# Attention of a decoder layer: the prompt's two key heads side by side, and for the samples one choice of blocks, two sequences side by side and a third page buffer

**Trace summary.** The page is one execution under the profiler, slowest core; times in us unless marked ns, Lnnn a source line. Parts: engine busy times, 40 slices in busy tenths (PEclk is TensorE's granted clock), DMA queues, the critical chain, the costliest instruction groups (busy, mean ns, idle before and its releaser), DMA issues. The chain is left out here.

```text
span 2589.1 us, 36882 instructions
## 1 busy us (share of the span) xinstructions
PE 2270.0 (88%) x11591; PEld 1972.4 (76%) x11591; DVE 1774.5 (69%) x4106; ACT 764.7 (30%) x1366; POOL 720.6 (28%) x653
## 2 busy tenths in 40 slices
PE   7984699887668899999589969999999999999989
PEld 5453589554458898998478858888899999999968
DVE  6834300665332206999989969999988988988852
ACT  2031111332113222333145423333332332332331
POOL 1320220200112233444134422222333333333302
PEclk9987798688788899999789989999999999999989
DMA  5115532500222114444076667777888888888620
GB/s 206 12 32 119 166 118 77 165 1 6 81 82 86 53 58 149 148 144 133 31 246 203 188 202 280 290 293 289 313 308 312 287 282 310 287 283 310 243 95 37
DMA packets 194122, 448.24 MB, mean 173 GB/s; under 512 B 26401, under 2 KB 109602, under 8 KB 184610
## 3 DMA queue, kind: packets, MB, share of 16 engines
q1 hardware_dynamic: 140082, 222.74, 26.3%
q0 software_dynamic: 44288, 156.92, 18.1%
q10 hardware_dynamic: 9648, 67.24, 6.5%
HBM read 394.07 MB, written 54.80 MB: 173 GB/s over the span
## 5 line engine op out<-in xcount | busy, mean ns | idle before, releaser
L2469 PE MATMUL e_ps<-w_hi,v_hi 128*128 128x448 f32 x1024 | 378.1, 369 | 25.6 <-DVE w_lo L2363 15.3
L2469 PE MATMUL e_ps<-w_lo,v_hi 128*128 128x448 f32 x1024 | 376.6, 368 | 0.0
L2469 PE MATMUL e_ps<-w_hi,v_lo 128*128 128x448 f32 x1024 | 376.3, 367 | 0.0
L2469 PEld LDWEIGHTS e_ps<-w_hi,v_hi 128*128 128x128 f32 x1024 | 193.8, 189 | 47.3 <-issue 24.1
L2469 PEld LDWEIGHTS e_ps<-w_hi,v_lo 128*128 128x128 f32 x1024 | 193.9, 189 | 16.0
L2469 PEld LDWEIGHTS e_ps<-w_lo,v_hi 128*128 128x128 f32 x1024 | 193.9, 189 | 15.7
L1449 PE MATMUL e_ps<-x_hi,u_hi 128*128 128x448 f32 x512 | 187.8, 367 | 17.6 <-DVE u_lo L2298 17.6
L1449 PE MATMUL e_ps<-x_lo,u_hi 128*128 128x448 f32 x512 | 187.5, 366 | 0.0
L1449 PE MATMUL e_ps<-x_hi,u_lo 128*128 128x448 f32 x512 | 187.4, 366 | 0.0
L2202 ACT ACTIVATE v_hi<-v_raw 128x512 fp32r<-128x512 f32 x256 | 157.2, 623 | 67.0 <-PE e_ps L2469 61.0
L2302 DVE TENSOR_TENSOR v_lo<-v_raw,v_hi 128x512 fp32r<-128x512 f32 x256 | 174.6, 684 | 0.2
(11 more groups left out here) (489 smaller groups left out, 5176.7 us busy)
## 6 DMA issues: line engine op xcount, KB each, us to landing
v_raw<-in_v_tab ACTq DMA_DIRECT2D x62, 1024.0 KB, 7.3
u_raw<-in_u_tab SPq DMA_DIRECT2D x64, 512.0 KB, 6.0
gate_scr<-gate_stage SPq DMA_DIRECT2D x14, 2048.0 KB, 9.3
mixT<-gate_scr SPq DMA_DIRECT2D x32, 896.0 KB, 6.1
r_u_raw<-in_u_tab SPq DMA_DIRECT2D x50, 512.0 KB, 3.9
gelu_scr<-mixT SPq DMA_DIRECT2D x32, 448.0 KB, 2.7
acts_and_rows<-gelu_scr SPq DMA_DIRECT2D x16, 896.0 KB, 7.2
m_w_raw<-in_w_mix SPq DMA_DIRECT2D x24, 512.0 KB, 3.6
```

The lines of the kernel that those rows point to most:

```text
L2469: mm = nc.tensor.matmul(ps[:, 4 + c % 4, 0:TD], as_r(v[:, c % 4, e]), as_r(w[:, b, e]), start=(e == 0 and n == 0), stop=(e == EG - 1 and n ...
```

**Timings so far.**

| what | us |
|---|---|
| median of 3 timed runs (2603.43 to 2611.04) | 2604.42 |
| the profiled execution | 2590.85 |
| its span, first to last instruction | 2589.1 |
| glu stage, 247.1 to 297.2 | 50.1 |
| prompt attention, 464.1 to 624.6 | 160.5 |
| sample attention, 624.6 to 788.1 | 163.5 |
| the rest behind the attention, 788.1 to 2589.0 | 1800.9 |

**Reference program.**

```python
def nsa_block(q, qpos, gates, kc, vc, kc_end, ks_bt, vs_bt, kw, vw, kwpos, n_sel):
    s = jnp.einsum('bqgrd,bcgd->bqgrc', qg, kc.astype(f32))
    p_cmp = masked_softmax(s, cmask)
    o_cmp = jnp.einsum('bqgrc,bcgd->bqgrd', p_cmp, vc.astype(f32))
    ...
    imp = imp.reshape(bsz, nq, N_KV, ns, CMP_PER_SEL).sum(axis=-1)
    score = jnp.where(future, NEG, jnp.where(forced, imp + FORCE_BONUS, imp))
    _, sel = lax.top_k(score, n_sel)
    ...
    o_sel = jnp.einsum('bqgrk,bqgkd->bqgrd', masked_softmax(s, smask), v_sel)
    ...
    o_win = jnp.einsum('bqgrk,bkgd->bqgrd', masked_softmax(s, wmask), vw.astype(f32))
    o = g[:, :, 0] * o_cmp + g[:, :, 1] * o_sel + g[:, :, 2] * o_win
```

**Patch.** Three things change, and one load moves.

**Prompt.** A unit is now a query head and a branch, with both key heads in it: 12 units in place of 24. The products of the two key heads alternate, one in the upper and one in the lower half of the array's rows (scores) or columns (values). The scores of a unit come in three groups (`PA_GROUPS`: tile 3; tiles 2 and 0; tile 1), each in one of two PSUM buffers of two banks, one bank for each key head. An operation of VectorE covers both heads. The scaling of tile 3 goes from VectorE to ScalarE. Transposes and copies are still made head by head. The second pair of buffers for probabilities lies in `qk` and `U`, so ScalarE first waits until the new rows in `qk` have been stored (`rows_stored`).

**Samples.** The products with compressed and new keys, the softmax over the compressed keys and the choice of blocks are made once for all four pairs, ahead of the loop. The products of the two sequences of a pair alternate (64 output partitions each). In `values` the transposed probabilities of one sequence (64 columns) are stationary and the 128 value columns move; the output is turned by one more transpose (`turn`). Pair 2 has a third page buffer, laid over `hT`, `qk` and `U`; its pages are asked for when the stage starts. The small tables are loaded during the prompt.

**The load of the input into `hT`** moves from the glu stage to the end of the samples, since pair 2's pages lie there.

```diff
@@ glu_stage, compress_stage
             sp.dma_start(w[:], k.d["w_glu"]).then_inc(ld, 16)
-            sp.dma_start(k.hT[:], k.d["xT"]).then_inc(k.x_loaded, 16)
...
-            sp.wait_ge(k.x_loaded, 16)
@@ prompt_attention_stage
+PA_GROUPS = (((3, 0),), ((2, 0), (0, 384)), ((1, 0),))
...
-        units = [(r, g, br) for r in range(REP) for g in range(2) for br in (CMP, SEL, WIN)]
+        units = [(r, br) for r in range(REP) for br in (CMP, SEL, WIN)]
...
+            load_tables(sp, k)
...
+            for n, (r, br) in enumerate(units):
+                exponentials(n, 0)
+                if br != CMP:
+                    exponentials(n, 1)
+                if n:
+                    evac(n - 1, 0)
+                if br != CMP:
+                    exponentials(n, 2)
+                    scale(n)
+                if n and units[n - 1][1] != CMP:
+                    evac(n - 1, 1)
...
+                for i, at in PA_GROUPS[j]:
+                    d = sp_[:, :, at + P * i:at + P * i + P]
+                    v.go(nc.vector.tensor_tensor(d, d, causal[:].unsqueeze(1).to_broadcast([P, 2, P]), ALU.add))
+                v.wait()
+                for i, at in PA_GROUPS[j]:
+                    v.go(nc.vector.tensor_reduce(mx[:, b, :, MX_AT[i]:MX_AT[i] + 1], sp_[:, :, at:at + P * (i + 1)], AX.X, ALU.max))
...
+                scores(n, 0)
+                if br != CMP:
+                    scores(n, 1)
+                if n:
+                    evac(n - 1, 0)
+                if br != CMP:
+                    scores(n, 2)
+                scale(n)
+                if n and units[n - 1][1] != CMP:
+                    evac(n - 1, 1)
...
+                    for i, at in PA_GROUPS[j]:
+                        for g in range(2):
+                            mm = nc.tensor.matmul(s_ps[:, x % 2, g, at:at + P * (i + 1)], k.qT[half[g], r, P * i:P * i + P],
+                                                  kT[half[g], 0:P * (i + 1)], start=True, stop=True)
@@ sample_attention_stage
+        third = [tiles(hT[:, 0:4096]), tiles(rows[:, 0:3072]), tiles(free[:, 0:1024])]
...
+            sp.wait_ge(k.rows_stored, k.n_rows)
+            for s in range(2):
+                sp.dma_start(third_win_k[:, s], k.d["win_kT"][4 + s]).then_inc(third_win_got, 16)
+            gather_pages(sp, third[0], k.d["sel_pool"], k.pages, 64, third_got[0])
...
+            sp.wait_ge(pv, 1)
+            window_rows(sp, k, 3, 0)
+            gather_pages(sp, k.sel_pages[0][:, 0:16], k.d["sel_pool"], k.pages, 96, k.sel_got[0][0])
+            sp.wait_ge(pv, 3)
+            sp.dma_start(k.hT[:], k.d["xT"]).then_inc(k.x_loaded, 16)
+            sp.wait_ge(k.x_loaded, 16)
...
+            for half in range(2):
+                for p in range(PAIRS):
+                    v.go(V.max(top[:, half, p], sc[:, half, p]))
...
+                for n in range(23):
+                    for s in range(2):
+                        blk = n - 1
+                        a = ptc[0:127, p, rows_of(s)] if n == 0 else pt[0:64 if blk >= 20 else P, blk, rows_of(s)]
...
+                        mm = nc.tensor.matmul(ps[rows_of(s), OUT_BANK, 0:P], a, val, start=(n == 0), stop=(n == 22))
...
+            for p in range(PAIRS):
+                if p + 1 < PAIRS:
+                    scores(p + 1)
+                if p:
+                    turn(p - 1)
+                transposes(p)
+                values(p)
```

More of the change, by code:

```diff
@@ L1008, in _ @@
+            evac(N - 1, 0)
+            evac(N - 1, 1)
+            output(REP - 1)
         @block.vector
@@ L1136, in values @@
                 mm.then_inc(pv_done, 1)
-            for n in range(N + 2):
-                if n < N:
-                    scores(n)
-                if 1 <= n <= N:
-                    transposes(n - 1)
+            for n, (r, br) in enumerate(units):
+                scores(n, 0)
+                if br != CMP:
+                    scores(n, 1)
+                if n:
+                    transposes(n - 1, 0)
+                if br != CMP:
+                    scores(n, 2)
                 if n >= 2:
@@ L1144, in _, with sample_tables @@
                     values(n - 2)
+                if n and units[n - 1][1] != CMP:
+                    transposes(n - 1, 1)
+            transposes(N - 1, 0)
+            values(N - 2)
+            transposes(N - 1, 1)
+            values(N - 1)
 NKEYS = PAST + 64
 NSEL = 33
+def sample_tables(k, sb):
+    t = Shared()
+    t.same, t.mine = sb("same_query", [P, P]), sb("my_head", [P, 8])
+    t.newm, t.winm, t.force = sb("new_mask", [P, PAIRS, 64]), sb("win_mask", [P, 8]), sb("force_row", [P, NSEL])
+    t.pick = k.hT[:].rearrange("p i t -> p (i t)")[0:64, 4096:4608].rearrange("p (a n) -> p a n", a=PAIRS)
+    t.loaded = k.sem("sa_ld")
+    return t
@@ L1151, in sample_attention_stage, with load_tables @@
+def load_tables(sp, k):
+    t = k.tables
+    for dst, src in ((t.same[:], "same"), (t.pick, "pick"), (t.mine[:], "mine"), (t.newm[:], "new_mask"),
+                     (t.winm[:], "win_mask"), (t.force[:], "force")):
+        sp.dma_start(dst, k.d[src]).then_inc(t.loaded, 16)
 def sample_attention_stage(nc, k):
@@ new lines, in values, with turn @@
+                mm.then_inc(pv, 1)
+            def turn(p):
+                pe.wait_ge(o_copied, p + 1)
+                nc.tensor.transpose(ps[:, OUT_BANK, 256:384], osb, k.ident[:]).then_inc(o_turned, 1)
+            pe.wait_ge(q_ready, 2)
+            pe.wait_ge(tab.loaded, 96)
+            for p in range(PAIRS):
+                for s in range(2):
+                    mm = nc.tensor.matmul(ps[rows_of(s), T_BANK, P * p:P * p + 127], q[:, 2 * p + s, :], k.kcT[:, 2 * p + s, 0:127],
+                                          start=True, stop=True)
@@ new lines, in _ @@
+            mm.then_inc(g_mm, 1)
+            scores(0)
+            pe.wait_ge(pn, 1)
+            nc.tensor.matmul(ps[:, T_BANK, :], tab.same[:], pc.rearrange("p a n -> p (a n)"), start=True, stop=True).then_inc(imp, 1)
+            pe.wait_ge(c_sc, 1)
+            pe.wait_ge(new_read, 1)
+            for p in range(PAIRS):
+                mm = nc.tensor.transpose(ps[:, T_BANK + 1, P * p:P * p + P], pc[:, p], k.ident[:])
+            mm.then_inc(c_td, 1)
+            for p in range(PAIRS):
+                if p + 1 < PAIRS:
+                    scores(p + 1)
+                if p:
+                    turn(p - 1)
+                transposes(p)
+                values(p)
@@ L1424 @@
+            turn(PAIRS - 1)
 F32R = mybir.dt.float32r
```

679 lines of the change are left out of this document (349 added, 330 removed).

**Forecast.** Bounds: in the prompt a softmax chain run 24 times, in the samples page waits, in glu SP's full queue. Gains 3.5 (glu) + 37 (prompt) + 64 (samples) = 104.5; 2604.42 - 104.5 = 2500 us, range 2484 to 2532.

**After the run.** Change in run time: -4.6%.

The changed kernel takes 2485.5 us in the median of 4 runs (2477.9 to 2492.4), the kernel before 2603.9 us (4 runs, 2600.4 to 2611.0): a ratio of 0.954, 95% interval 0.950 to 0.958, 118 us less. The forecast was 2500, range 2484 to 2532: the time lies 14.5 us under the forecast and 1.5 us inside the lower end of the range.

The account below looks back on a forecast made before the run.

Parts of the forecast that it names:

- Samples, 64 forecast: Sample stage: its path shrinks from 161.9 to 92.3 us, 69.6 less, reduced to a gain of 64 (range 50 to 70).
- The 5 us put on top: Samples: 5 us taken off the 69.6 us gain for values that run cold; three cold ones would be 15.
- So 27.8 stays: Samples, head: earlier tables save about 3 us, small products and choice for three more pairs cost some 3; 27.8, give or take 3.
- Prompt, 37 forecast: Prompt attention: 160.5 us stage gains 37 us (range 17 to 44), a query head taking 28 us against 40 before.
- The ring: Prompt: no engine is full, so a VectorE-ScalarE cycle sets the unit's time: 10.9 us, 10.3 after CMP, 5.2 for CMP.
- The 28: Prompt: us taken for a query head, between 26.4 with warm TensorE and 32.5 with all its path work at half clock.
- Glu, 3.5 forecast: Glu stage: moving the input load away gains 3.5 us, taken between 2.5 and 4.1.
- VectorE decides: 296.67 - 294.19: Glu stage: with SP done at 290.2 and POOL at about 292.6, VectorE ends the stage at 294.19, 2.5 us earlier.
- The half clock (1): Rival 1, prompt: TensorE at half clock in every unit, or late ScalarE copies; gain 0 to 17, 2520 to 2537; chance 0.13.
- Alternating products do overlap (2): Rival 2, prompt and samples: claimed alternating products don't overlap, values 11.6 in place of 6, total 2533 us; chance 0.07.
- The third buffer hides its fetch (3): Rival 3, samples: claimed the buffer hides nothing, a second page wait of up to 26 us stands, total 2524; chance 0.04.
- No drain at a change of halves was seen (4): Rival 4, prompt and samples: claimed each change of array halves costs a drain; at 0.15 us each, 2624 us; chance 0.04.

Follow-up runs that it names:

- run 12: Not a follow-up run: words from "the chain being run 12 times in place of 24", the prompt's 12 units in place of 24; no time of its own.

**Why the prediction held, point by point.**

- **Samples, 64 forecast, 74.5 measured: the mis-sized term.** Head 23.6 for 27.8; transposes 4.4, 4.5 and 5.1 for 4.5, 4.5 and 4; values 5.4 three times for 6; fetch 26.6 for 26.2; scores 5.8 for 6; end 1.2 for 1.3. Sum 87.3 for 92.3. The 5 us put on top for values at half clock did not come: the clock was 0.88, not 0.76, and all four values took the full-clock time; on the path behind the head only the scores of pair 3, behind the wait, ran longer (5.8 us, where pair 2's took 3.6). The head was the other half of the error, in the step "So 27.8 stays". TensorE, the selected scores of the first pair and the product that the choice of blocks begins with, before and now:

```profile
633.69 6.91 PE L1370 MATMUL sa_ps<-sel_pages,q_heads 128*64 128x512 f32 x16
...
640.53 0.49 PE L1377 MATMUL sa_ps<-U,same_query 128*128 128x128 f32 x2
```

```profile
592.64 3.60 PE L1460 MATMUL sa_ps<-sel_pages,q_heads 128*64 128x512 f32 x16
...
596.17 1.12 PE L1530 MATMUL sa_ps<-kwT,same_query 128*128 128x512 f32 x2
```

  With the tables there, TensorE's first product starts 3.1 us earlier in the stage (1.6 us after its start, before 4.7), and the choice for four pairs, from its product to the end of the scaling, takes 2.8 us more (14.7 for 11.8); both were forecast, and cancel. What was left out lies between the two: the choice's product stood directly behind the selected scores, 6.91 us. Side by side these take 3.60, and the stretch from the first product to the choice's is 3.9 us shorter (7.4 for 11.3).
- **Prompt, 37 forecast, 37.0 measured.** The ring was the right picture: scaling put back into it costs what it lasts (5.8 us), and a warm TensorE brings the period to the warm value (26.2 for 26.4). Inside that warm period two terms were off and cancelled: SEL to WIN 9.9 for 10.9, since the second head's copy that I counted there falls into CMP, and CMP with SEL 16.3 for 15.5. In the changed kernel CMP with SEL takes 18.4 to 19.6: there the half clock falls. The 28, taken between 26.4 and 32.5 without a row that gives it, came out at 28.3 to 29.5, and start and tail at 8.5 for 11.1. That these cancel to the tenth is luck.
- **Glu, 3.5 forecast, 1.25 measured.** The step "VectorE decides: 296.67 - 294.19" did not hold. SP is done early, at 291.49, and VectorE at 290.95 + 4.46 = 295.41, but the next stage's first instruction comes at 297.40, 2.0 us later; before, it came 0.6 us behind SP's end. Nor is VectorE shown to decide. The rows, of the run with the third buffer asked for late, are VectorE's last work, POOL's last issue and the next stage's first instruction, only 0.5 us behind VectorE (291.12 + 4.46 = 295.58):

```profile
291.12 4.46 DVE L722 SCALAR_TENSOR_TENSOR mixT<-glu_sig,g_out_ssm_sb,glu_rinv 128x576 f32<-128x576 f32 x4 [0.75 <-ACT glu_rinv L705]
292.00 0.54 POOL L652 DMA_DIRECT2D cmp_pages<-in_cmp_pool  x1 [0.17 <-issue]
...
296.10 0.34 ACTq L796 DMA_DIRECT2D cmp_rope<-in_cmp_rope  x1
```

  In the eleven profiles without the input in this stage the next one begins 0.5 to 2.9 us behind VectorE's end, and 3.4 to 3.8 behind that of POOL's last issue, once 4.4. POOL fits better than VectorE, but no run moves it, so what ends the stage now stays open.
- **The input's load** was issued at 662.93, took 8.9 us and landed before the last copy: free, as forecast.
- **The sum** was 104.5, the stages gave 113.2 with 0.5 from compress, the timed runs 118; the 5 us between lie within what the part behind varies by. 2485.5 is so near the edge of the range that the five later runs of the changed kernel, 2482.2 in the median, lie below it.
- **Rivals.** The half clock (1) is real, but filling the gaps gave back 7.5 us in the prompt, not 20 or more. Alternating products do overlap (2), at the full rate: 5.39 us against 10.69 is 99% of a factor of 2. The Trainium skill ("TensorE: Matmul & The Clock Gate", "Part 3: Packing small matmuls — row/col tiling") reports 2.38 times the rate for three column tiles, which is 79% of 3; the 4.8 us that the prediction worked out from it did not show with two halves. The third buffer hides its fetch (3); the 26 us that the rival adds to 2500 make 2526, not its 2524. No drain at a change of halves was seen (4).
- **Open:** what the alternation of scores brings in the prompt, and how its 37 us divide between the scaling moved to ScalarE (5.8), wider instructions (2.5) and the chain being run 12 times in place of 24 (the rest, argued and not shown by a run of its own). Of the samples' 74.5 us the early request has 21.9 and the order of the two sequences some 22 as measured by taking each out alone; the single choice, the tables and the swapped operands have no run of their own. What ends the glu stage is open too.

**What to carry to other kernels.**

Look for the chain that is run again and again, price it as a ring over all engines, and give each round more independent work; the engine that seems busiest may only be slow because it is left idle between rounds. Two products in different halves of the array run together fully when they are issued in turn (1.98 of 2); runs of eight records to a half overlapped in part, runs of 46 not at all. Filling an idle gap with work that changes nothing can pay when the clock would fall in it. A wait on the profile is worth only what stands behind it: 11.3 us removed by reordering gave 2.8, while shortening the fetch itself gave 6.6.

**What was not expected of the hardware.**

- Loads named by a table issue slowly: POOL's groups of four came every 5.6 us, and in 2.8 to 2.9 of them, with four numbers to read and the loop to turn, nothing was issued; with numbers read ahead and no loop 16 issues took 9.6 us.
- With four products (eight records) to a half, products of the other half start ahead of some that stand before them in the list (values of the prompt 3.07 us where one after the other would be 4.7; pair 2's scores 5.3 for 7.3); with 46 records of one sequence ahead they don't (10.69).
- In three of the twelve profiles with the change TensorE's clock fell to the lower level some 3 us into the sample stage, though it was working (granted clock 0.76 to 0.77 in the first 14 to 15 us, 0.95 to 1.00 in the others), in one of them behind an unchanged prompt. In the two with the samples themselves unchanged it cost 3.2 us. What decides it no run shows.
- The unchanged part behind varies between 1797 and 1815 us at a granted clock of 0.96 to 0.97.
